# RWKV chunk products, inverse and recurrence as one stage, even heads on partitions 0-63, odd heads on 64-127

### What is the reference?

```python
def rwkv7_time_mix(z_b, mu, w0, w_up, a0, a_up, g_up, k_k, k_a, r_k, gn_g, gn_b):
    ...                                   # token shift, projections, decay, rate a, gate g
    def step(state, inp):                 # one position, all heads
        r_t, w_t, k_t, v_t, kk_t, a_t = inp
        sa = jnp.einsum('bhvk,bhk->bhv', state, -kk_t)
        state = (state * w_t[:, :, None, :] + sa[..., None] * (kk_t * a_t)[:, :, None, :]
                 + v_t[..., None] * k_t[:, :, None, :])
        return state, jnp.einsum('bhvk,bhk->bhv', state, r_t)
    _, ys = lax.scan(step, s0, xs)
    ...                                   # y: group norm per head
    y = y * gn_g.astype(f32) + gn_b.astype(f32)
    bonus = jnp.sum(r_h * k * r_k.astype(f32), axis=-1, keepdims=True) * v_h
    y = y + bonus.reshape(Bn, S, B_WIDTH)
    return (y * g.astype(f32)).astype(z_b.dtype)
```

### What does the change do?

The three functions become one, `rwkv_chain`, in one block. Even heads keep partitions 0-63 and odd heads 64-127 for every operand and result, so 16 matrices of 64x64 fill eight columns of matrices on 128 partitions. Transposes are matmuls against a 64x64 identity of the same partition half. Level 0 of the inverse is a subtraction and a turn; the products RbT, RkT and Z, the turns of B and Kd and the bonus go between the two product groups of a level; and the masks of levels 1 to 5 and two parts of the ending are computed on POOL. Products into the state and Y accumulate in PSUM. The group norm's gains get the new layout, the masks cover 128 partitions, and the first block's constants are a separate tile. The removed lines are those of the functions above; the core of `rwkv_chain` follows (`mm` is `nc.tensor.matmul`, `quad(par)` the 64 partitions of a parity).

```diff
-        rwkv_invert(K, NT, XT)
-        rwkv_recur(K, T, layer, W, rT, AT, V, B, Kd, XT, AkT, RbT, RkT, bonus, g_rows)
+        W, g_rows, KdT, bonusT = (sb(n, [P, 2, SEQ]) for n in ("W", "g_rows", "KdT", "bonusT"))
+        rwkv_inputs(K, T, layer, z, rT, W, AT, BT, KdT, bonusT, g_rows)
+        rwkv_chain(K, T, layer, W, rT, vT, AT, BT, KdT, bonusT, g_rows)
...
+                def turn_rows(name):
+                    src, _, b = rows_of[name]
+                    for c in chunks:
+                        for tile in range(2):
+                            for par in PARITIES:
+                                last = mm(bank[b][quad(par), c * P + tile * HD:c * P + (tile + 1) * HD],
+                                          src[quad(par), tile, c * RC:(c + 1) * RC], ident(par), start=True, stop=True)
+                    last.then_inc(*pe.mark(name))
+                def products(name):
+                    left, right, b = pairs_of[name]
+                    for c in chunks:
+                        for tile in range(2):
+                            for par in PARITIES:
+                                last = mm(bank[b][quad(par), c * P + tile * HD:c * P + (tile + 1) * HD],
+                                          left[quad(par), tile, c * RC:(c + 1) * RC], right[quad(par), tile, c * RC:(c + 1) * RC],
+                                          start=True, stop=True)
+                    last.then_inc(*pe.mark(name))
+                products("NT")
+                products("AkT")
+                t.wait_ge(*dve(("mask", 0)))
+                for h in halves:
+                    for m in of_half(h):
+                        for par in PARITIES:
+                            last = mm(bank[2 + h][quad(par), (m % 4) * HD:(m % 4 + 1) * HD], level_at(0, m)[quad(par)], ident(par),
+                                      start=True, stop=True)
+                    last.then_inc(*pe.mark(("N0", h)))
+                turn_rows("V")
+                for i in levels:
+                    t.wait_ge(*pool(("mask", i)))
+                    if i == 1:
+                        t.wait_ge(*act("NT"))
+                    for h in halves:
+                        t.wait_ge(*dve(("X", i, h)))
+                        for m in of_half(h):
+                            for par in PARITIES:
+                                last = mm(bank[h][quad(par), (m % 4) * HD:(m % 4 + 1) * HD], level_at(i, m)[quad(par)],
+                                          x_at(m, 0)[quad(par)], start=True, stop=True)
+                        last.then_inc(*pe.mark(("NX", i, h)))
+                    if i <= 2:
+                        turn_rows(after[i])
+                    elif i == 3:
+                        t.wait_ge(*act("V"))
+                        products("RbT")
+                    elif i == 4:
+                        t.wait_ge(*act("B"))
+                        products("RkT")
+                        t.wait_ge(*act("Kd"))
+                        for m in range(2 * NRC):
+                            for par in PARITIES:
+                                last = mm(bank[6][quad(par), m:m + 1], bonusT[quad(par), m % 2, (m // 2) * RC:(m // 2 + 1) * RC],
+                                          K.c("ones")[quad(par), 0:1], start=True, stop=True)
+                        last.then_inc(*pe.mark("bonus"))
+                    else:
+                        t.wait_ge(*dve("AkT"))
+                        for m in range(2 * NRC):
+                            for par in PARITIES:
+                                last = mm(bank[7][quad(par), m * HD:(m + 1) * HD], mat(AkT, m)[quad(par)], mat(V, m)[quad(par)],
+                                          start=True, stop=True)
+                        last.then_inc(*pe.mark("Z"))
+                    for h in halves:
+                        t.wait_ge(*act(("NX", i, h)))
+                        for m in of_half(h):
+                            for par in PARITIES:
+                                at = (m % 4) * HD
+                                if i < last_level:
+                                    mm(bank[2 + h][quad(par), at:at + HD], x_at(m, 1)[quad(par)], mat(NX, m)[quad(par)], start=True, stop=True)
+                                last = mm(bank[2 + h][quad(par), SEQ + at:SEQ + at + HD], mat(NX, m)[quad(par)], x_at(m, 1)[quad(par)],
+                                          start=True, stop=True)
+                        last.then_inc(*pe.mark(("XNX", i, h)))
+                t.wait_ge(*dve(("X", NLEV, 0)))
+                t.wait_ge(*dve(("X", NLEV, 1)))
...
                 for c in chunks:
+                    in_chunk = slice(c * RC, (c + 1) * RC)
+                    heads = [(tile, par, 2 * c + tile) for tile in range(2) for par in PARITIES]
                     if c:
                         t.wait_ge(*dve(("S", c - 1)))
+                        for tile, par, m in heads:
+                            last = mm(bank[0][quad(par), tile * HD:(tile + 1) * HD], AT[quad(par), tile, in_chunk],
+                                      S[quad(par), c % 2, tile, :], start=True, stop=True)
                         last.then_inc(*pe.mark(("rhs", c)))
+                    y_out = lambda tile, par, m: bank[3][quad(par), m * HD:(m + 1) * HD]
+                    s_out = lambda tile, par: bank[2][quad(par), tile * HD:(tile + 1) * HD]
                     t.wait_ge(*dve(("rhs", c)))
+                    for tile, par, m in heads:
+                        last = mm(bank[1][quad(par), tile * HD:(tile + 1) * HD], x_at(m, 1)[quad(par)], rhs[quad(par), tile, :],
+                                  start=True, stop=True)
                     last.then_inc(*pe.mark(("U", c)))
                     t.wait_ge(*act(("U", c)))
                     if c < NRC - 1:
+                        for tile, par, m in heads:
+                            mm(s_out(tile, par), mat(Kd, m)[quad(par)], mat(V, m)[quad(par)], start=True, stop=False,
+                               skip_group_check=True)
+                            last = mm(s_out(tile, par), mat(B, m)[quad(par)], U[quad(par), c % 2, tile, :], start=False, stop=True,
+                                      skip_group_check=True)
                         last.then_inc(*pe.mark(("S", c)))
+                    for tile, par, m in heads:
+                        mm(y_out(tile, par, m), mat(RkT, m)[quad(par)], mat(V, m)[quad(par)], start=True, stop=False,
+                           skip_group_check=True)
                         if c:
+                            mm(y_out(tile, par, m), rT[quad(par), tile, in_chunk], S[quad(par), c % 2, tile, :],
+                               start=False, stop=False, skip_group_check=True)
+                        last = mm(y_out(tile, par, m), mat(RbT, m)[quad(par)], U[quad(par), c % 2, tile, :], start=False, stop=True,
+                                  skip_group_check=True)
                     last.then_inc(*pe.mark(("Y", c)))
...
                 t.wait_ge(*dve("y"))
+                for m in range(2 * NRC):
+                    for par in PARITIES:
+                        c, tile = divmod(m, 2)
+                        last = mm(bank[5][quad(par), tile * SEQ + c * RC:tile * SEQ + (c + 1) * RC], mat(Y, m)[quad(par)], ident(par),
+                                  start=True, stop=True)
                 last.then_inc(*pe.mark("y_turned"))
             @block.scalar
...
+            @block.gpsimd
+            def _(g):
+                g.wait_ge(*act("NT"))
+                for i in levels:
+                    if i >= 3:
+                        g.wait_ge(*(pe(("NX", i - 3, 1)) if i > 3 else dve(("X", 1, 1))))
+                    nc.gpsimd.tensor_tensor(NL[:, i % 3, :, :].rearrange("p h (m s) -> p (h m) s", s=RC), all_m(NT[:, :, :]),
+                                            K.c(f"level{i}").unsqueeze(1).broadcast_to([P, 2 * NRC, RC]),
+                                            ALU.mult).then_inc(*pool.mark(("mask", i)))
+                g.wait_ge(*act("bonus"))
+                L = lambda ins: link(g, K.pool_chain, ins)
+                gn = lambda i: T.gn[:, i, :].unsqueeze(1).broadcast_to([P, NRC, P])
+                nc.gpsimd.tensor_tensor(scale[:, :, :], by_chunk(g_rows[:, :, :]), gn(0), ALU.mult)
+                L(nc.gpsimd.tensor_tensor(all_m(shift[:, :, :]), all_m(V[:, :, :]), bonus[:, :].unsqueeze(2).broadcast_to([P, 2 * NRC, HD]), ALU.mult))
+                L(nc.gpsimd.tensor_tensor(shift[:, :, :], shift[:, :, :], gn(1), ALU.add))
+                nc.gpsimd.tensor_tensor(shift[:, :, :], shift[:, :, :], by_chunk(g_rows[:, :, :]),
+                                        ALU.mult).then_inc(*pool.mark("shift_ready"))
...
+                def masked(name, dst, mask):
+                    b = pairs_of[name][2]
+                    v.wait_ge(*pe(name))
+                    return nc.vector.tensor_tensor(all_m(dst[:, :, :]), per_m(bank[b][:, :]), level(mask, 2 * NRC), ALU.mult)
+                v.wait_ge(*pe("NT"))
```

(174 more changed lines are left out.)

152 lines of the change are left out of this document (51 added, 101 removed).

### What does the profiler show before the change?

One profiled execution on the slowest core, in us unless ns is written; L12 is line 12 of the kernel. 1 busy time (PEld: TensorE's weight loads), 2 busy tenths in 40 slices (PEclk: granted clock), 3 DMA queues, 4 the chain that ended last, 5 costly groups with the idle time before them and its releaser, 6 DMA issues. The chain is left out here.

```text
span 3406.6 us, 45569 instructions
## 1 busy us (share of the span) xinstructions
PE 3044.0 (89%) x17550; PEld 2583.1 (76%) x17550; DVE 2124.3 (62%) x2985; ACT 1543.8 (45%) x2285; POOL 0.2 (0%) x4
## 2 busy tenths in 40 slices
PE   6798899789879999999999799959899898869898
PEld 5695787778567777877777687938888787849787
DVE  3426475343539888898887476466377666475466
ACT  3213333321328777787776343445243434354333
POOL 0000000000000000000000000000000000000000
PEclk9756999875589999999999899979999999979999
DMA  6300354410027888888886454504455455315351
GB/s 241 125 1 25 124 187 147 140 47 1 1 118 308 325 322 340 320 332 345 321 331 271 164 188 160 190 21 138 160 185 187 154 192 182 107 33 209 137 189 64
DMA packets 106540, 598.92 MB, mean 176 GB/s; under 512 B 25012, under 2 KB 33546, under 8 KB 37528
## 3 DMA queue, kind: packets, MB, share of 16 engines
q1 hardware_dynamic: 99144, 590.97, 46.2%
q10 hardware_dynamic: 7248, 5.88, 0.6%
HBM read 593.91 MB, written 6.12 MB: 176 GB/s over the span
## 5 line engine op out<-in xcount | busy, mean ns | idle before, releaser
L2143 DVE TENSOR_TENSOR expert_w_low<-weight_ring,expert_w_high 128x1024 fp32r<-128x1024 f32 x528 | 629.2, 1223 | 74.7 <-ACT expert_w_high L2090 64.1
L624 PE MATMUL psum<-hnT_parts,weight_high 128*128 128x512 f32 x1760 | 635.4, 403 | 23.0 <-DVE weight_low L672 23.0
L2090 ACT ACTIVATE expert_w_high<-weight_ring 128x1024 fp32r<-128x1024 f32 x528 | 552.5, 1058 | 95.8 <-PE psum L2019 54.1
L626 PE MATMUL psum<-hnT_parts,weight_low 128*128 128x256 f32 x1760 | 498.4, 283 | 0.0
L624 PEld LDWEIGHTS psum<-hnT_parts,weight_high 128*128 128x128 f32 x1760 | 335.8, 191 | 106.4 <-DVE weight_low L672 24.5
L474 PE MATMUL psum<-hnT_parts,slab_high 128*128 128x256 f32 x2016 | 372.4, 288 | 26.2 <-DVE slab_low L517 26.2
L672 DVE TENSOR_TENSOR weight_low<-weight_ring,weight_high 128x1024 fp32r<-128x1024 f32 x330 | 383.9, 1219 | 13.3 <-ACT weight_high L666 13.3
L474 PEld LDWEIGHTS psum<-hnT_parts,slab_high 128*128 128x128 f32 x2016 | 321.8, 197 | 28.3 <-DVE slab_low L517 28.3
L626 PEld LDWEIGHTS psum<-hnT_parts,weight_low 128*128 128x128 f32 x1760 | 338.1, 192 | 3.8
L517 DVE TENSOR_TENSOR slab_low<-weight_ring,slab_high 128x2048 fp32r<-128x2048 f32 (+3 forms) x120 | 205.4, 1725 | 210.1 <-ACT slab_high L509 210.1
L666 ACT ACTIVATE weight_high<-weight_ring 128x1024 fp32r<-128x1024 f32 x330 | 323.7, 1044 | 14.5 <-PE psum L638 8.3
(11 more groups left out here) (391 smaller groups left out, 4901.3 us busy)
## 6 DMA issues: line engine op xcount, KB each, us to landing
weight_ring<-in_moe_w SPq DMA_DIRECT2D x264, 1024.0 KB, 6.7
weight_ring<-in_w_in SPq DMA_DIRECT2D x52, 1024.0 KB, 6.5
weight_ring<-in_ffn_w_gate SPq DMA_DIRECT2D x44, 1024.0 KB, 4.8
weight_ring<-in_ffn_w_up SPq DMA_DIRECT2D x44, 1024.0 KB, 6.3
weight_ring<-in_ffn_w_down SPq DMA_DIRECT2D x44, 1024.0 KB, 4.8
weight_ring<-in_ffn_w SPq DMA_DIRECT2D x33, 1024.0 KB, 4.8
weight_ring<-in_w_gate SPq DMA_DIRECT2D x24, 1024.0 KB, 4.8
weight_ring<-in_w_branch SPq DMA_DIRECT2D x24, 512.0 KB, 3.4
```

Source lines behind the costliest of these rows:

```text
L624: nc.tensor.matmul(out, hi[:, kt, :], hn[2][:, kt, :, :], start=(kt == 0), stop=(kt == KT - 1), skip_group_check=True)
L626: last = nc.tensor.matmul(out[:, 0:SEQ], lo[:, kt, :], hn[0][:, kt, :], start=False, stop=(kt == KT - 1), skip_group_check=True)
L2090: nc.scalar.activation(part(0, k, half), raw(c, k, half), ACT.Copy).then_inc(high[k].sem, 1)
L2143: nc.vector.tensor_tensor(part(1, k, half), raw(c, k, half), as_f(part(0, k, half)), ALU.subtract).then_inc(low[k].sem, 1)
```

### What were the times without the change?

| | us |
|---|---|
| median of 3 runs | 3408.59 (3407.75 to 3412.88) |
| the profiled execution's own time | 3408.69 |
| its span in the trace | 3406.6 |
| PE busy | 3044.0 (89%) |
| DVE busy | 2124.3 (62%) |
| ACT busy | 1543.8 (45%) |
| POOL busy | 0.2 |

### Did it help?

Run time went down by 4.1%.

The changed kernel takes 3270.9 us (median of 4 runs, 3269.19 to 3272.88) against 3410.74 us before: a ratio of 0.9593, 95% interval 0.9579 to 0.9606, 139.8 us less. The profiled execution has a span of 3267.2 us; PE is busy 2916.1 us in it, DVE 2074.1, ACT 1531.9 and POOL 20.9.

The account below looks back on a forecast made before the run. TensorE was taken to bound the stage: 59 us instead of 102 per layer at the same clock, about 85 us over two layers, plus a few us for a higher clock, gave 3320 us, range 3285 to 3347.

Parts of the forecast that it names:

- TensorE bounds the stage: In the stretch the change rewrites, TensorE sets the pace: busy 58.28 of 61.70 us in the inverse.
- 16 paired products cost 1.7 us at the low clock: Groups of 16 products, parities alternated on opposite partition halves: half of 3.62 us with the drain left out, about 1.7 us.
- At the same clock: Per layer, first product to last Y product, granted clock unchanged: 59 us where 102 stood.
- up to 40 us more: Extra saving if more of the array at work raises the granted clock; only a few us of it counted.
- my sum: Saving over the stages of two layers, clock unchanged: about 85 us.
- The ending on VectorE buys almost nothing: End of the stage: half-length VectorE operations gain almost nothing, as TensorE's compression takes 13.88 us before Y's turn.
- The strongest way to slower: Matmuls writing different partitions of one PSUM bank do not overlap: levels cost 13.6 us, total near 3430 us; slower 0.04.
- The saving reaches the end: After the stage: the weight ring is full (DMA share 0.00 to 0.01), so the about 85 us should reach the end.

### Why the prediction had the direction right and the size wrong

The change took the kernel from 3410.74 to 3270.9 us, 139.8 us less; I had forecast 3320 us, with 3285 to 3347 as the range. The main cause has two factors on TensorE, which sets the pace of the stage: products of even and odd heads, on opposite partition halves and next to each other in the queue, overlap in pairs (16 of them take 1.73 us instead of 3.41 at the same low clock); and with that work the granted clock goes from 0.50 (1.2 GHz) to 1.00 (2.4 GHz), where 16 take 0.93 us.

- TensorE bounds the stage: right for the inverse. Before, it was busy 58.28 of the inverse's 61.70 us; after, 20.60 of the levels' 21.60 us, but only 8.03 of 11.20 us in the recurrence, where it waits for VectorE and ScalarE between the steps. With the level masks moved back from POOL to VectorE the kernel took 3269.64 us, no different from the change, so these masks are not on the path on either engine.
- 16 paired products cost 1.7 us at the low clock: right. The first groups of the stage, at a granted clock of 0.50, start 1.73 us apart.
- "At the same clock": this step failed. I worked out 59 us from the first product to the last Y product of a layer and took it as the likeliest case; the clock's rise stood beside it as "up to 40 us more", of which I counted little. The stretch fell from 102.0 us to 39.3 us (148.4 to 187.65), because the clock was 1.00 in all but its first 6 us; then 16 products take 0.93 us. The missing 20 us a layer are the 40 us that I had set aside. That pairs raise the clock is shown apart from the change: with products of constants, whose results nothing reads, added on the other partition half to the old inverse, its clock rose from 0.50 to 1.00, a level fell from 10.23 to 6.26 us and the kernel took 3365.63 us; with such products in the recurrence too it took 3348.38 us. So the clock alone is worth 62 us in the old code, with twice the products in many groups.
- Even with the full 40 us my sum comes to 125 us saved, 15 short. Of these about 7 us lie at the end of the stage (next point), 4 us in the second layer, whose products before the change ran mostly at the low clock, and 3 us outside the two stages.
- The ending on VectorE buys almost nothing: right only at the low clock, so it failed with the step above. Before, the last operation on Y was done 0.6 us after the compression, and a shorter ending alone could give no more than that. But the compression now starts at the high clock too and takes 10.14 us instead of 13.88, and then the old ending would have come last: in the old code with added products up to the last product of Y the compression took 10.77 us, and the turn of Y behind it still began 14.5 us after the compression's start, having waited 3.76 us for VectorE. In the changed kernel Y is ready at 193.1 us, and the turn begins at 197.7 us, 10.1 us after the compression's start. The end of the stage, from the compression's start, fell from 16.7 to 13.1 us a layer, and it took both to get there.
- The strongest way to slower, no overlap within one PSUM bank, did not occur: the pairs that take 1.73 us instead of 3.41 write one bank.
- The saving reaches the end: right; 136.7 of 139.4 us of span lie within the two stages.

How the 139.8 us divide can be told only in the order of the runs: about 62 us come with the clock alone; about 33 us lie between that kernel and the new stage with even heads first and odd heads after (3315.3 us, single runs 3308 to 3330), which is layout, shorter VectorE and ScalarE operations, one block for three and some overlap (16 products in 2.68 us at the low clock), not separated further; the last 44 us come with the alternation, most of it overlap (a level of 4.31 instead of 6.27 us at the same clock) and part of it a clock that rises 8 us a layer earlier. The shares would differ in another order. Why the clock also rose, later, with the parities grouped, while added products at one in eight of the old inverse left it at 0.50 (3411.86 us), is not settled.

### What carries over to other kernels?

Where a stage of small matmuls uses one corner of TensorE, look at its granted clock before pricing a packing of them: if the stage sits at 0.50, price the change at both levels and ask which is likelier, since the clock may be worth as much as the overlap. Whether the clock is in reach can be tried cheaply by adding products of constants on the idle partition half to the old code: here one beside every product of the inverse raised it, one in eight did not. And ask what stands next in TensorE's queue, and what comes last once it is faster: here the compression took over the end of the stage from VectorE.

### What did the runs show of the hardware?

- TensorE can be busy and still at the low clock: in the inverse before it was busy 58.28 of 61.70 us, and the clock was 0.50 throughout, while every product used partitions 0-63 for operands and result. The Trainium skill, TensorE: Matmul & The Clock Gate, table "Why this matters for your kernels", advises to keep TensorE busy continuously to get past the throttle; in this stretch that was not enough, and the measurement decides.
- The clock can fall in a short wait and stay down: before, the first layer's products ended at 1.00 (160.2 to 167.3 us), it fell to 0.50 in the 4.09 us in which TensorE waited for VectorE's first masks, and it stayed there to the end of the compression.
- It can also fall while TensorE is busy: in the changed kernel's compression it was 1.00 up to 191 us and 0.50 from 192 us, with TensorE busy without a gap (10.10 of 10.10 us).
- Products on opposite partition halves overlap in full although both write one PSUM bank: 16 in 1.73 us instead of 3.41, at the same clock.
- Products added on the idle half made the old inverse faster (10.23 to 6.26 us a level) though nothing reads them.
- POOL's float32 product of 128x512 took 1.04 to 1.27 us in this stage, VectorE's 0.69 us; off the path the difference cost nothing.
